# The latents' and the context's rows, taken together before, run at an offset through the out-projection, the MLP and the norms around them

**Trace summary.** How to read it: one execution, slowest core, us unless ns; L and a number is a source line. 1 busy time by engine, 2 the same in 40 slices (tenths; PEclk the granted TensorE clock), 3 DMA queues, 4 the chain that set the end, 5 groups by cost and what they waited for, 6 DMA issues and landing times.

```text
span 1760.9 us, 23096 instructions
## 1 busy us (share of the span) xinstructions
PE 1637.2 (93%) x8912; PEld 1411.1 (80%) x8912; DVE 1034.9 (59%) x1462; ACT 573.6 (33%) x912; POOL 563.4 (32%) x312
## 2 busy tenths in 40 slices
PE   6799988989987999999999997997999799999998
PEld 6688877988876888888888886886898688888887
DVE  3758966784766766656656346286553554444442
ACT  1532244661242121221221226233563432222221
POOL 0234654001222222222232223335202344444442
PEclk9799999988998999999999997998899899999999
DMA  7233311102323434444443221221001233333332
GB/s 275 72 120 120 95 55 49 37 13 84 120 81 97 128 96 143 121 120 120 135 124 88 71 60 48 72 78 55 1 1 49 58 98 96 96 95 91 92 93 94
DMA packets 159400, 155.95 MB, mean 89 GB/s; under 512 B 6336, under 2 KB 123728, under 8 KB 159312
## 3 DMA queue, kind: packets, MB, share of 16 engines
q1 hardware_dynamic: 159312, 154.72, 28.7%
HBM read 152.61 MB, written 2.10 MB: 88 GB/s over the span
## 4 chain that ended last, share of the span: by engine, by line
PE 81%; DVE 10%; ACT 4%; issue 3%; DMA 1%; SPq 1%; POOL 0%; DVEq 0%; ACTq 0%; POOLq 0%
PE psA L1618 26%; PE psB L1618 26%; PE ps L1587 3%; PE psS L1286 2%; PE ps L1286 2%; PE psA L1405 2%; PE psA L1406 1%; PE psA L1407 1%; PE psB L1405 1%; PE psB L1407 1%; PE psB L1406 1%; PE psS L1346 1%; DVE Ab L1219 1%; DVE scr L1005 1%; DVE macc L827 1%
## 5 line engine op out<-in xcount | busy, mean ns | idle before, releaser
L448 POOL TENSOR_TENSOR Wlo<-raw,Whi 128x1024 fp32r<-128x1024 f32 x172 | 418.4, 2433 | 1052.4 <-ACT Whi L559 1052.4
L559 ACT ACTIVATE Whi<-raw 128x1024 fp32r<-128x1024 f32 x180 | 190.7, 1060 | 743.1 <-PE psB L1618 333.7
L1219 DVE TENSOR_TENSOR Ab<-Tb 128x768 f32<-128x768 f32 (+1 forms) x64 | 158.7, 2480 | 186.5 <-ACT Tb L768 186.5
L1618 PE MATMUL psA<-Ahi,Whi 128*128 128x512 f32 x480 | 148.9, 365 | 14.5 <-DVE Alo L878 6.1
L1618 PE MATMUL psA<-Alo,Whi 128*128 128x512 f32 x480 | 146.7, 360 | 0.0
L1618 PE MATMUL psA<-Ahi,Wlo 128*128 128x512 f32 x480 | 146.3, 359 | 0.0
L1618 PE MATMUL psB<-Ahi,Whi 128*128 128x512 f32 x480 | 144.7, 356 | 0.0
L1618 PE MATMUL psB<-Alo,Whi 128*128 128x512 f32 x480 | 144.6, 355 | 0.0
L1618 PE MATMUL psB<-Ahi,Wlo 128*128 128x512 f32 x480 | 144.3, 355 | 0.0
L1618 PE MATMUL psA<-Hhi,Whi 128*128 128x512 f32 (+1 forms) x384 | 116.6, 358 | 8.7 <-DVE X L983 8.7
L827 DVE SCALAR_TENSOR_TENSOR macc<-modraw,csil,macc 128x512 f32<-128x512 f32 x112 | 108.9, 1030 | 18.1 <-DMA modraw<-in_w_mod_dram 18.0
(11 more groups left out here) (300 smaller groups left out, 3339.9 us busy)
## 6 DMA issues: line engine op xcount, KB each, us to landing
raw<-in_w_ff_dram SPq DMA_DIRECT2D x128, 512.0 KB, 4.1
modraw<-in_w_mod_dram SPq DMA_DIRECT2D x72, 512.0 KB, 4.2
raw<-in_w_in_dram SPq DMA_DIRECT2D x36, 512.0 KB, 3.7
modst<-in_w_mod_dram SPq DMA_DIRECT2D x16, 512.0 KB, 5.1
raw<-in_w_out_dram SPq DMA_DIRECT2D x16, 512.0 KB, 4.3
modat<-in_w_mod_dram SPq DMA_DIRECT2D x8, 512.0 KB, 3.8
modraw<-in_dft_lat_dram SPq DMA_DIRECT2D x8, 257.0 KB, 3.7
Xin<-in_x_dram SPq DMA_DIRECT2D x4, 512.0 KB, 10.2
```

The costliest lines, as they stand in the source:

```text
L448: nc.gpsimd.tensor_tensor(Wlo[:, s, :], raw[:, s, :], Whi[:, s, :], ALU.subtract).then_inc(S["lo_done"], 1)
L559: nc.scalar.activation(Whi[:, slot, :], raw[:, slot, :], ACT.Copy).then_inc(S["hi_done"], 1)
L1219: V.tensor_tensor(Ab[:, k % 2, 0:w], Tb[:, k % 2, 0:w], Tb[:, k % 2, 0:w], ALU.mult).then_inc(S["h_full"], 1)
L1618: last = mm(dst[:, c0:c0 + cn], wt, x[:, i, c0:c0 + cn], start=f, stop=e)
```

**Old kernel.**

| what | value |
|---|---|
| median time of 3 runs | 1762.69 us |
| the profiled execution's own time, its span | 1762.71 us, 1760.9 us |
| TensorE busy in the span | 1637.2 us (93%) |
| VectorE, ScalarE, GpSimd busy | 59%, 33%, 32% |
| mean granted clock of TensorE | 0.961 |
| granted clock, 465 to 490 us and 1060 to 1080 us | 0.78, then 0.50 and 0.52 |
| TensorE busy, 520 to 540 us and 1050 to 1080 us | 8.46 of 20 us, 20.09 of 30 us |
| matmuls of 512 and of 256 columns, one start to the next, at full clock | 0.23 us, 0.12 us |
| a 512-column and a 256-column matmul of one weight, from pair to pair | 0.35 us |
| ScalarE's copy of a weight unit's high part, mean | 1060 ns |

**Reference program.**

```python
for l in range(DEPTH):                      # DEPTH = 2, D_MODEL = 1024, D_FF = 4096
    need_ctx = l < DEPTH - 1
    a_lat = modulate(x, norm1_g[l], mod_lat[0], mod_lat[1])    # RMS norm, scale, shift
    a_ctx = modulate(h, norm1_g[l], mod_ctx[0], mod_ctx[1])
    # one input projection (w_in), attention, retention and Fourier heads, one out-projection (w_out)
    m_lat, m_ctx = token_mixers(a_lat, a_ctx, w_in[l], w_out[l], ..., need_ctx)
    x = x + mod_lat[2] * m_lat
    x = x + mod_lat[5] * sq_relu_mlp(modulate(x, norm2_g[l], mod_lat[3], mod_lat[4]), w_ff1[l], w_ff2[l])
    if need_ctx:
        h = h + mod_ctx[2] * m_ctx
        h = h + mod_ctx[5] * sq_relu_mlp(modulate(h, norm2_g[l], mod_ctx[3], mod_ctx[4]), w_ff1[l], w_ff2[l])
return x
# mod_lat and mod_ctx: silu of a conditioning vector times w_mod[l], six parts of 1024
# sq_relu_mlp(h, w1, w2) = square(relu(h @ w1)) @ w2
```

**Modification.** The 768 columns are taken as two spans, `LATENT` and `CONTEXT`, with norms of their own (`NORMS`, six of them). In layer 0:

- The out-projection runs its eight tiles for the latents and then, from weights kept in a new store of six units (`Shi`, `Slo`), again for the context. The sums and the spread of the latents' norm stand behind the context's second and third tile.
- The first MLP chunk is done for the latents alone. The context's norm stands between the first tiles of that chunk. The chunks after it run on both spans as before.
- The four units of the first matrix for chunk 0 are loaded again near the end and used for the context. The last units of the second matrix run for the latents first (chunk 7), then, loaded again, for the context (chunks 7 and 0 summed in one accumulation). That makes twelve more units (`TAIL`).
- Layer 1 begins its projection on the latents' tiles as soon as their norm is there. The context's norm stands behind its first unit.
- The modulation work of layer 0's late part moves from the out-projection and the first four MLP units into the first chunk, and the streams for layer 1 move one chunk back.

```diff
-UL = UP + UO + UF
+TAIL = 12
+BASE = [0, UP + UO + UF + TAIL]
+UNITS = 2 * (UP + UO + UF) + TAIL
...
+STASH = 6
...
     CW = [COLS, LAT]
-    SPLITS = [[(0, 512), (512, 256)], [(0, 512)]]
+    LATENT, CONTEXT, BOTH = (0, LAT), (LAT, COLS), (0, COLS)
+    NORMS = [(0, 0, BOTH), (0, 1, LATENT), (0, 1, CONTEXT), (1, 0, LATENT), (1, 0, CONTEXT), (1, 1, LATENT)]
+    WIDE_LOW = (3, 4)
...
+
+    def columns_of(span):
+
+        return [(c0, c1, s) for c0, c1, s in ((LAT, COLS, 1), (0, LAT, 0)) if span[0] <= c0 and c1 <= span[1]]
...
+                        m_load(MOD1 - 8 + c * 8 + k, slot, m2(slot), mod_src(1, c * 2 - 2 + k // 4, k % 4))
+                    elif l == 0 and k < 5:
+                        late(7 + k)
 
             for k in range(4):
                 w_load(uf + k, (uf + k) % 2, r8((uf + k) % 2), ff1_src(l, k), False)
-                if l == 0:
-                    late(8 + k)
+                if l == 0 and k in (1, 2):
+                    for i in ((4, 5), (6,))[k - 1]:
+                        late(i)
             if l == 0:
                 sp.wait_ge(S["lin_ready"], UO)
                 tmp_load(1)
-            with sp.Fori(0, 6) as c:
-                half(c, l == 0)
-            half(6, False)
-            for k in range(4):
-                u = uf + 60 + k
-                w_load(u, u % 2, r4(u % 2), ff2_src(l, NCHUNK - 1, k), False)
+                half(0, False)
+                with sp.Fori(1, 7) as c:
+                    half(c, True)
+            else:
+                with sp.Fori(0, 7) as c:
+                    half(c, False)
+            last = [(2, NCHUNK - 1, k) for k in range(4)]
+            if l == 0:
+                last = [(1, 0, k) for k in range(4)] + last + [(2, c, k) for k in range(4) for c in (NCHUNK - 1, 0)]
+            for i, (w, c, k) in enumerate(last):
+                u = uf + 60 + i
+                if w == 1:
+                    w_load(u, u % 2, r8(u % 2), ff1_src(l, k), False)
+                else:
+                    w_load(u, u % 2, r4(u % 2), ff2_src(l, c, k), False)
...
+        def low_stash(i):
+
+            if i == 0:
+                pool.wait_ge(S["mod_used"], MID + 8 - MOD0)
+            if i == NSA:
+                pool.wait_ge(S["modp_ready"], 7)
+            u = UP + 2 + i
+            pool.wait_ge(S["hi_done"], u + 1)
+            nc.gpsimd.tensor_tensor(Slo[:, i, :], raw[:, u % 2, :], Shi[:, i, :], ALU.subtract).then_inc(S["lo_done"], 1)
...
-            low_parts(l * UL + UP + 2, l * UL + UP + UO + 2)
-            norm(2 * l + 1, CW[l])
-            low_parts(l * UL + UP + UO + 2, min((l + 1) * UL + 2, DEPTH * UL))
+            uf = BASE[l] + UP + UO
+            if l == 0:
+                for i in range(STASH):
+                    low_stash(i)
+                low_parts(uf, uf + 2)
+                norm(1)
+                norm(2)
+                low_parts(uf + 2, BASE[1] + 2)
+            else:
+                low_parts(uf - UO + 2, uf + 2)
+                norm(5)
+                low_parts(uf + 2, UNITS)
...
+        def hi_stash(i):
+
+            u = UP + 2 + i
+            act.wait_ge(raw_in[u % 2], u // 2 * 16 + 16)
+            if i == 0:
+                act.wait_ge(S["pv_ready"], 8 * NT)
+                act.wait_ge(S["aoT_ready"], NT)
+            nc.scalar.activation(Shi[:, i, :], raw[:, u % 2, :], ACT.Copy).then_inc(S["hi_done"], 1)
...
                         else:
                             nc.scalar.activation(dst, src, ACT.Silu if g == 3 else ACT.Copy).then_inc(S["p_ready"], 1)
                 hi_static(u0 + u + 2)
+                if l and u == 0:
+                    norm(4)
                 if u == 0:
                     prep(l)
                 if u == 2:
...
+
+            first, lin, hid = (0, CW[l]) if l else LATENT, LIN_FF[l], HID[l]
+            if l == 0:
+                for u in range(UO):
+                    if u < STASH:
+                        hi_stash(u)
+                    if u >= 1:
+                        stat_squares(1, u - 1, S["resid_done"], u)
+                stat_squares(1, 7, S["resid_done"], 8)
+                hi_static(uf)
+                stat_squares(2, 0, S["resid_done"], 9)
+                norm_root(1)
+                hi_static(uf + 1)
+                stat_squares(2, 1, S["resid_done"], 10)
+                for j in range(4):
+                    norm_hi(1, 2 * j)
+                    norm_hi(1, 2 * j + 1)
+                    stat_squares(2, 2 + j, S["resid_done"], 11 + j)
+                for m in (6, 7):
+                    stat_squares(2, m, S["resid_done"], 9 + m)
+                norm(2)
+            else:
...
             for k in range(4):
                 hi_static(uf + k + 2)
-                relu(32 * l + k, 0, k % 2, k, lin0 + k)
+                relu(hid + k, 0, k % 2, k, lin + k + 1, first)
 
...
-                if l == 0:
+            if l == 0:
+                end = lin + 4 + 12 * (NCHUNK - 1)
+                for k in range(4):
+                    hi_static(uf + 62 + k)
+                    relu(32 + k, 0, k % 2, k, end + k + 1, CONTEXT)
+                for k in range(4):
+                    hi_static(uf + 66 + k)
                     for m in (2 * k, 2 * k + 1):
-                        stat_squares(2, m, COLS, S["resid_done"], 64 + m + 1)
+                        stat_squares(3, m, S["resid_done"], RES_FF[0] + 56 + m + 1)
+                norm_root(3)
+                for k, his, ms in ((0, (0, 1), (0, 1)), (2, (2,), ()), (4, (), (2, 3)), (6, (3,), ()), (8, (4, 5), (4, 5)), (8, (6, 7), (6, 7))):
+                    for i in his:
+                        hi_static(uf + 70 + i)
+                    if k < KT:
+                        norm_hi(3, k)
+                        norm_hi(3, k + 1)
+                    for m in ms:
+                        stat_squares(4, m, S["resid_done"], RES_FF[0] + 64 + m + 1)
...
-                V.tensor_tensor(Ab[:, k % 2, 0:w], Tb[:, k % 2, 0:w], Tb[:, k % 2, 0:w], ALU.mult).then_inc(S["h_full"], 1)
-                dve.wait_ge(S["h_hi"], f + 1)
-                V.tensor_tensor(Hlo[:, hpar, k, 0:w], Ab[:, k % 2, 0:w], Hhi[:, hpar, k, 0:w], ALU.subtract).then_inc(S["h_lo"], 1)
-
-            lin0 = 104 * l + 8
-            for k in range(4):
...
+                def context(m):
+
+                    resid(0, 2, m, m % 2, 8 + m + 1, CONTEXT)
+                    if m >= 2:
+                        sq_add(2, m - 1)
+
+                context(0)
+                norm_root(1)
+                context(1)
+                for j in range(4):
+                    norm_full(1, 2 * j)
+                    norm_full(1, 2 * j + 1)
+                    context(2 + j)
+                context(6)
+                context(7)
+                late(4, macc)
+                norm(2)
+                for k in range(4):
+                    if k < 3:
+                        late(5 + k, macc)
+                    hidden(k, 0, k, LATENT)
+            else:
+                for m in range(KT):
+                    resid(1, 2, m, m % 2, LIN[1] + m + 1, LATENT)
...
-                    sq_add(2, m - 1)
-            if l == 0:
                 dve.wait_ge(S["mod_evac"], 24)
                 gain(1, 0)
                 gain(1, 1)
+                end = lin + 4 + 12 * (NCHUNK - 1)
+                for k in range(4):
+                    hidden(32 + k, 0, k, CONTEXT)
+                for m in range(KT):
+                    resid(0, 5, m, m % 2, end + 4 + m + 1, LATENT)
+                    if m >= 2:
+                        sq_add(3, m - 1)
+                norm_root(3)
+
+                def context(m):
+
+                    resid(0, 5, m, m % 2, end + 12 + 3 * (m // 2) + m % 2 + 2, CONTEXT)
+                    if m >= 2:
+                        sq_add(4, m - 1)
+
+                for js, ms in (((0, 1), (0, 1)), ((2, 3, 4, 5), (2, 3)), ((6, 7), (4, 5, 6, 7))):
+                    for j in js:
+                        norm_full(3, j)
+                    for m in ms:
+                        context(m)
+            else:
+                with dve.Fori(0, 3) as cc:
+                    half(cc * 2, 0, 0)
+                    half(cc * 2 + 1, 1, 0)
...
-            def tile(dst, slot, offs, hi_, lo_, opens=True, closes=True):
+            def tile(dst, weights, offs, hi_, lo_, span, opens=True, closes=True):
 
                 for i, off in enumerate(offs):
-                    wh, wl = Whi[:, slot, off:off + P], Wlo[:, slot, off:off + P]
+                    wh, wl = weights[0][:, off:off + P], weights[1][:, off:off + P]
                     first, fin = opens and i == 0, closes and i == len(offs) - 1
                     for wt, x, f, e in ((wh, hi_, first, False), (wh, lo_, False, False), (wl, hi_, False, fin)):
-                        for c0, cn in SPLITS[l]:
-                            last = mm(dst[:, c0:c0 + cn], wt, x[:, i, c0:c0 + cn], start=f, stop=e)
+                        for c0, c1, _ in reversed(columns_of(span)):
```

(190 more changed lines are left out.)

310 lines of the change are left out of this document (160 added, 150 removed).

**Effect.** Run time went up by 0.68%.

The changed kernel took 1776.55 us (median of seven runs, 1767.31 to 1781.73) beside 1762.69 us before. The ratio is 1.0068 with a 95% interval of 1.0040 to 1.0095: slower by about 12 us, where 22 us less was forecast. The profiled execution took 1781.73 us, the longest of the seven.

The account below looks back on a forecast made before the run. TensorE was taken to set layer 0's time, except at two norms and one wait behind the first MLP units. Savings of 7 + 11 + 4 = 22 us gave 1741 us, between 1728 and 1755 in 8 of 10 cases.

Parts of the forecast that it names:

- The first two terms: Layer 0: 7 us from the 15.2 us gap after the out-projection, 11 us from the 11.5 us wait for macc.
- the third term: Between the layers: about 14 us of TensorE's 18.3 us gap return, less some 10 us in the tail; net 4 us.
- The price of twelve half-used weight units: In layer 0's tail: twelve extra units lose about 1 us each, some 10 us after what is ready ahead.
- The way to a slower time that the prediction named: Tail: copies queued behind norm steps stretch twelve units to 6 us; late modulation wait moves into first chunk; 1767 us.

Follow-up runs that it names:

- the front half alone: Kernel before plus only the out-projection and norm at an offset and late modulation in the first chunk; no unit loaded twice; 1753.96 us, ratio 0.9917.

**Why the prediction was wrong.**

The prediction added three terms: 7 us from the norm behind the out-projection, 11 us from the wait for the late modulation, and 4 us net between the layers, 22 us in all and 1741 us. The measured time was 1776.55 us, 12 us slower than before by the ratio of 1.0068.

- **The main cause is the second half of the change**, the context's first MLP chunk moved to the end and the offset across the layer boundary. With the front half alone the kernel took 1753.96 us, 0.83% less than before. With the offset across the boundary added it was 0.37% less, and with the first chunk put off as well 0.68% more. So putting the chunk off, with eight of the twelve extra loads, cost 1.05% (18.5 us). The offset at the boundary cost some 0.46% (8 us); that size is uncertain, as the two intervals overlap (0.9883 to 0.9950 and 0.9934 to 0.9993) and the medians are only 2.4 us apart.
- **The first two terms were right in kind and a little high in size.** The gap of 15.2 us behind the out-projection closed, and the 11.5 us wait for the late modulation fell to 1.2 us. With the front alone, the stage from the out-projection to the third MLP chunk took 187.3 instead of 211.1 us, 23.8 us less. Some 7 us came back in the six full chunks behind it (415.4 instead of 408.4 us), where layer 1's modulation streams now end one chunk later and TensorE waits 3.2 us for their sums, and 4 us in the stage behind, the tail. Net 13.1 us by the traces and 14.6 us by the ratio, where the two terms had 18 us.
- **The step that failed is the third term, and in it the assumption that moved work keeps its price.** In place of 4 us won, the four stages grew by 22.8 us from the front alone to the whole change (781.9 to 804.7 us). The 192 matmuls of 256 columns (23 us) that left the first chunk were counted as the same work in another place, with 10 us for loading weights again. Against the run with the offset but nothing put off, the first stage gave back 13.0 us of them (185.1 to 172.1 us), the six full chunks lost 6.8 us (414.7 to 421.5 us), and the tail grew by 23.0 us (58.0 to 81.0 us; 81.6 to 86.0 us in the four other runs with the chunk put off). Net 17 us lost. The other 5.8 us are the offset at the boundary, which was to give 14 us back.
- **Why the first chunk gave back so little:** its context columns had been covering waits. TensorE's waits in the first stage are 11.9 us, against 7.8 us with nothing put off. One of 4.5 us stands before the third weight unit: its copy (501.85 us) and low part (502.96 us) came only when the latents' tiles of the first two units were done, with no context tile behind them to cover the time; with nothing put off the wait there is 0.8 us. Three more, 5.0 us in all for `Tb`, `macc` and `X`, end at 559 to 567 us, where VectorE has worked almost without a pause since 537 us on the late modulation and the squares of the hidden tiles. With half of the late work left out, the stretch from the third MLP unit to the third chunk fell from 80.6 to 73.1 us, and the waits for `Tb` and `macc` went; the 4.5 us stayed.
- **The rest of it is TensorE's clock.** Behind the waits that ended at 505.71 and 567.18 us, a dozen matmuls of 512 columns each started every 0.43 us instead of every 0.23 us, at a granted clock of 0.50, the lower of its two levels. So TensorE's busy time in the stage fell by only 17.2 us (178.6 to 161.4 us) for 23 us of work taken out. Two stretches of the changed kernel, and then the run with nothing put off (columns as in the stage tables: window, length, busy us and number of instructions of TensorE, weight loads, VectorE, ScalarE and GpSimd, then TensorE's clock, DMA share, GB/s):

```profile
494.00:514.00 20.00, 15.46 (x58) 12.17 (x57) 16.80 (x23) 8.72 (x17) 8.40 (x6) 0.83 0.47 148
554.00:574.00 20.00, 15.00 (x58) 11.55 (x57) 13.98 (x17) 4.28 (x5) 5.47 (x3) 0.83 0.34 106
```

```profile
422.00:587.30 165.30, 158.78 (x947) 139.88 (x946) 102.72 (x138) 49.23 (x73) 46.80 (x23) 1.00 0.31 94
```

- **The late work on VectorE is slowed by GpSimd.** VectorE and GpSimd ahead of those three waits, in the changed kernel's timeline (start us, us, what):

```profile
550.35 0.96 DVE L1325 TENSOR_TENSOR Hlo<-Ab,Hhi 128x768 fp32r<-128x768 f32 x1 [0.91 <-ACT Hhi L839]
551.23 4.88 DVE L939 SCALAR_TENSOR_TENSOR macc<-modraw,csil,macc 128x512 f32<-128x512 f32 x4
556.03 0.94 DVE L1323 TENSOR_TENSOR Ab<-Tb 128x768 f32<-128x768 f32 x1
...
551.35 2.88 POOL L483 TENSOR_TENSOR Wlo<-raw,Whi 128x1024 fp32r<-128x1024 f32 x1 [4.65 <-ACT Whi L614]
```

- A late piece of four instructions takes 4.9 us here beside GpSimd's low part of 2.9 us; the same four instructions took 2.73 us before the change at 556.99 us, with no low part running. The Trainium skill, page "SBUF — State Buffer", section "SBUF: two separate sides", says that a VectorE instruction with two SBUF inputs and a GpSimd instruction that reads SBUF lock each other out of a shared pair of ports for a whole instruction. The trace agrees: the group is 2.1 us longer when the two meet. The change did not bring the collision in: before it, the low part met the square of the hidden tile instead (2.56 us at 561.12 us, against 0.94 us above).
- **Between the layers the waits were exchanged, not removed.** 14 us were to return there. With the front alone, the joint norm's waits are 9.9 us. With the offset and nothing put off, TensorE waits 11.0 us for the context's residual tiles and 7.5 us for layer 1's fourth weight unit, whose copy stands behind the context's norm, and 3 us of other work, on ScalarE. Other orders of the two queues did not help the whole change: the 7.5 us wait turned into one of 8.5 us for an evacuation, and the two waits of 4.2 and 4.5 us into 3.5 and 4.7 us. VectorE's norm steps, ScalarE's copies and GpSimd's low parts all stand in the same 20 us, and another one of them ended last each time.
- **The price of twelve half-used weight units was not the mistake.** Some 10 us had been set for the units loaded again, which feed only 24 matmuls of 256 columns each and by the prediction's estimate come at best one in 3.8 to 4.1 us. In the tail of the changed kernel the waits for `Wlo` are only 3.4 us. TensorE stood still there longer for VectorE's residual tiles, 9.2 us.
- The way to a slower time that the prediction named, a tail in which weight copies queue behind norm steps and a late modulation wait that moves into the first chunk, pointed at the right places and had the mechanism in part. Its sum was too small by its own terms: 2 us more for each of twelve units and the 11 us not won come to some 35 us over 1741 us, while it gave 1767 us.

The 6.8 us lost in the six full chunks are explained only in part. Before the fifth of them TensorE stands still for 3.4 to 3.9 us in all five traces with the chunk put off and in none of the three without; this is where its loop starts its second pass. The profile puts the wait down to a low part of GpSimd. But with nothing put off the same tile started at 863.21 us, ahead of the matching low part at 864.19 us, so TensorE waited for something else, and for what stays open. The first tile behind this wait took 9.86 instead of 8.40 us, with the granted clock at 0.95 over the next 34 us. The rest are tiles of 768 columns, which took 8.48 us in some chunks and 8.32 us in others, in all eight traces; among the tiles of the first matrix the longer time stands in three of the six chunks here and in one with nothing put off. Why is not shown.

**What to carry to other kernels.**

Work moved off the busiest engine frees time only if that stretch then still waits for nothing else: look at the second engine of the stretch first, here VectorE with 143 us busy in the 211 us of the stage, and ask what the moved work had been covering. Here 23 us of matmuls taken out of a stretch gave 13.0 us back, with new waits and a lower granted clock behind them. Splitting a stage so that one half covers the other's norm paid where the cover was plain matmuls with weights at hand, as in the out-projection (the 15.2 us gap behind it closed). It did not pay where the covering half needs the same vector engines, weight copies and residual tiles as the norm itself.

**What the runs showed of the hardware.**

The granted clock differed between executions at the same instructions. In the window 265 to 290 us, ahead of anything that was changed, the profile of the changed kernel has a clock of 0.52:

```profile
265.00:290.00 25.00, 23.76 (x120) 21.86 (x122) 10.81 (x19) 4.32 (x8) 9.95 (x13) 0.52 0.00 1
```

A kernel that differs only in the order of the tail's queues, and so has the same instructions up to there, had 1.00:

```profile
265.00:290.00 25.00, 22.86 (x203) 20.84 (x203) 18.53 (x34) 7.19 (x15) 16.21 (x19) 1.00 0.00 1
```

120 matmuls ran in the first case and 203 in the second, and the out-projection started at 414.25 and 401.1 us. TensorE had waited the same 2.75 us at that point in both. The low clock came back in one other profile of the six runs (0.52 with the order of both the tail's and layer 1's queues changed); the other five had 0.93 to 1.00 there. So an execution can fall 12 to 13 us behind at instructions that another one passes at full clock, and what decides it is not shown. The kernel before spread from 1759.18 to 1781.88 us in 31 runs; how much of that has this cause is not shown either. The stages above, cut at the same places of the program, leave this stretch out and so say more than the spans do.
